# A hybrid encoder layer on eight cores: attention slots placed among the dense units by another weighting

## The diff under test

`_slots` walks over two stretches of the unit list. In each it hands out the attention slots so that the share of slots given out, each weighted with its key count, follows the share of the units' `COST` that has gone by. The second stretch runs from GA of part 0 (third pair) to DN of part 2 and holds slots 21 to 163. A unit without an entry in `COST` counts 8. The change gives every kind an entry. Gate and input projection units count 6 instead of 8, output projection units 4 instead of 8, down units 12 instead of 8, transposes 1 instead of 1.5; UP, BP, BS and PM keep their values. The operations and their order within the dense list and within the attention stay the same.

```diff
-COST = {"T1": 1.5, "T2": 1.5, "PM": 1, "BP": 4, "BS": 4}
+COST = {"T1": 1, "T2": 1, "PM": 1, "BP": 4, "BS": 4, "GA": 6, "GB": 6, "U": 6, "Q": 6, "K": 6, "V": 6, "O": 4, "UP": 8, "DN": 12}
```

## The computation

```python
h = rmsnorm(x) * g_pre_mix
u_pool, q, k, v = split(h @ w_in)            # 512 columns each; 8 heads of 64
y_pool = multiscale_pool(u_pool) @ w_br_pool
# stick-breaking attention, strictly causal, s < t:
#   A[t,s] = sigmoid(z_ts) * prod_{s<j<t} (1 - sigmoid(z_tj))
y_sb  = stick_breaking_attention(q, k, v) @ w_br_sb
gates = sigmoid(h @ w_gate + b_gate)         # 2 x 1024 columns
m     = (gates[:, :1024] * y_pool + gates[:, 1024:] * y_sb) @ w_out
x     = x + rmsnorm(m) * g_post_mix
h2    = rmsnorm(x) * g_pre_mlp
x     = x + rmsnorm(relu(h2 @ w_up)**2 @ w_down) * g_post_mlp
```

## Baseline

| | before |
|---|---|
| profiled execution, slowest core | 1257.02 us (span 1255.5 us) |
| spans of the eight cores | 1237.2 to 1255.5 us |
| mean granted TensorE clock, by core | 0.924 to 0.937 |
| TensorE matmul busy | 1051.0 us (84%) |
| VectorE busy | 698.1 us (56%) |
| ScalarE busy | 567.7 us (45%) |
| GpSimd busy | 404.1 us (32%) |
| DRAM | 173.62 MB read, 37.75 MB written |

### Profiler output for the unedited kernel

The page is one execution under the profiler, slowest core; times in us unless marked ns, Lnnn a source line. Parts: engine busy times, 40 slices in busy tenths (PEclk is TensorE's granted clock), DMA queues, the critical chain, the costliest instruction groups (busy, mean ns, idle before and its releaser), DMA issues.

```text
span 1255.5 us, 20533 instructions; the slowest of 8 cores (1237.2 to 1255.5 us)
## 1 busy us (share of the span) xinstructions
PE 1051.0 (84%) x6352; PEld 485.3 (39%) x6352; DVE 698.1 (56%) x984; ACT 567.7 (45%) x1009; POOL 404.1 (32%) x431
## 2 busy tenths in 40 slices
PE   1898478877999787976889999897699989949995
PEld 1443233433444333433434444343344434424442
DVE  2436845786674355478856636557667463263304
ACT  3555253655664334545465543354555442243210
POOL 0233235232343345422333334553233343200003
PEclk9999778987999988989889999899699999979998
DMA  8823189444486847932347554263123224823431
GB/s 219 215 57 71 26 220 193 192 100 103 101 183 120 153 106 175 274 132 101 101 102 179 158 147 139 100 253 134 34 101 135 86 75 114 313 85 111 158 135 68
DMA packets 29866, 171.67 MB, mean 137 GB/s; under 512 B 4288, under 2 KB 4288, under 8 KB 16192
## 3 DMA queue, kind: packets, MB, share of 16 engines
q1 hardware_dynamic: 23184, 129.32, 29.2%
q0 software_dynamic: 6576, 41.03, 19.8%
HBM read 173.62 MB, written 37.75 MB: 168 GB/s over the span
## 4 chain that ended last, share of the span: by engine, by line
PE 61%; DVE 17%; DMA 8%; issue 8%; ACT 3%; POOL 1%; DVEq 1%; SPq 0%; POOLq 0%; ACTq 0%
PE pd L449 18%; PE pd L454 13%; PE pd L431 6%; PE pt L387 4%; DVE RR L659 4%; PE pd L420 4%; PE pd L444 4%; DMA WS<-w_down 3%; DMA WS<-w_gb 3%; PE po L400 3%; PE pd L439 3%; PE pz L376 3%; PE pd L423 2%; DMA ATB<-x 2%; DVE ST L583 1%
## 5 line engine op out<-in xcount | busy, mean ns | idle before, releaser
L659 DVE TENSOR_TENSOR_SCAN RR<-pz,RR,MSK 128x512 f32<-128x512 f32 x192 | 235.6, 1269 | 152.0 <-ACT pz L487 149.8
L760 POOL TENSOR_TENSOR AA<-RR 128x1024 bf16<-128x1024 f32 (+3 forms) x160 | 266.2, 1664 | 5.7 <-DVE RR L659 0.6
L454 PE MATMUL pd<-WS,ATB 128*128 128x512 bf16 x1024 | 235.5, 386 | 12.4 <-DMA WS<-w_down 10.6
L449 PE MATMUL pd<-H,WS 128*128 128x512 bf16 x1024 | 236.0, 388 | 2.6 <-ACT H L517 2.5
L487 ACT ACTIVATE pz<-pz 128x512 f32<-128x512 f32 (+3 forms) x320 | 151.6, 514 | 139.2 <-PE pz L376 139.2
L718 DVE TENSOR_TENSOR ATB<-pd,HB 128x512 bf16<-128x512 f32 x128 | 88.1, 689 | 121.5 <-ACT HB L547 121.4
L431 PE MATMUL pd<-HT,WS 128*128 128x512 bf16 x512 | 130.6, 408 | 26.3 <-DMA WS<-w_gb 11.8
L454 PEld LDWEIGHTS pd<-WS,ATB 128*128 128x128 bf16 x1024 | 97.3, 99 | 132.4 <-issue 22.7
L494 ACT ACTIVATE AS<-pt 128x1024 bf16<-128x1024 bf16 (+3 forms) x160 | 144.0, 900 | 6.4 <-PE pt L387 6.4
L449 PEld LDWEIGHTS pd<-H,WS 128*128 128x128 bf16 x1024 | 98.2, 99 | 122.6 <-issue 12.2
L547 ACT ACTIVATE HB<-pd 128x512 f32<-128x512 f32 x128 | 76.4, 597 | 134.9 <-PE pd L449 129.8
(11 more groups left out here) (85 smaller groups left out, 967.8 us busy)
## 6 DMA issues: line engine op xcount, KB each, us to landing
WS<-wbf SPq DMA_DIRECT2D x54, 1024.0 KB, 5.0
wbf<-WS SPq DMA_DIRECT2D x22, 1024.0 KB, 8.4
WS<-wbf SPq DMA_DIRECT2D x20, 768.0 KB, 6.1
WS<-w_up POOLq DMA_DIRECT2D x12, 1024.0 KB, 8.8
WS<-w_down POOLq DMA_DIRECT2D x12, 1024.0 KB, 11.3
WS<-w_gb POOLq DMA_DIRECT2D x12, 768.0 KB, 9.8
X<-x SPq DMA_DIRECT2D x16, 512.0 KB, 9.0
out<-X SPq DMA_DIRECT2D x16, 512.0 KB, 8.3
```

The costliest lines, as they stand in the source:

```text
L449: i = e.matmul(bank(u), wblk(u, 8 * (a % 4) + k), H2[:, k, :], start=k == 0, stop=k == 7)
L454: i = e.matmul(bank(u), AT[:, 8 * (j % 4) + f, a * 128:(a + 1) * 128], wblk(u, 4 * f, 512), start=j % 4 == 0 and f == 0, stop=j % 4 == 3 a ...
L659: e.tensor_tensor_scan(out=r[:, hd, c0 + 1:513], data0=PZ[(2 * n + hd) % 3][:, c0:512], data1=MSK[:, 0:512 - c0], initial=1.0 if t["diag"] ...
L760: e.tensor_tensor(out=AA[n % 3][:, :, c0:512], in0=r[:, :, c0:512], in1=r[:, :, c0 + 1:513], op=ALU.subtract).then_inc(su_d, 1)
```

## Forecast, written ahead of the run

VectorE was taken to bound the output and input projections and the norm, TensorE or weight loads the rest. 7 us from moved slots and 2 us from filled weight waits took 1258 us to about 1249 us, range 1240 to 1260.

## On the chip

Faster: a run takes 1.0% less time than it did.

The kernel after the change took 1245.56 us (median of four runs; 1259.24 us before, four runs on the same chip), a ratio of 0.9896 with a 95% interval of 0.9871 to 0.9921, which is 13 us faster. The profiled execution took 1243.33 us; its cores' spans are 1228.7 to 1241.8 us, where before they were 1237.2 to 1255.5 us, and the mean granted clock is 0.929 to 0.938.

The account below looks back on a forecast made before the run.

Parts of the forecast that it names:

- The mechanism: VectorE bounds the input projections, output projection and norm behind it; TensorE or the weight load bounds the other stages.
- The prices of a slot: A full-width slot costs VectorE 2.5 us in stages it bounds, and TensorE roughly 1.2 us in a down stage.
- the net of moving slots: Output and input projections to down stages: 1.3 us on each of 8.7 slots, 11 us at most, taken as 7 us.
- The cut: From 11 to 7 us: waits behind scans (39.8 us) and second norm (37.3 us) lie partly at the start and in latencies.
- The 2 us for filled weight waits: Slots in the first down stage fill some of the 10.6 us that down stages wait for weights: 2 us gained.
- the gate slots are neutral: Slots moved out of the gate stages, 2 from each, bring neither gain nor loss.
- removing them from the first two gate stages returns nothing: In the first and second gate stages weights come late, so taking slots out gives no time back.
- The way to a slower kernel: Down stages: closer slots multiply score-matmul waits, 14 us new waits against 5 of gain, 1267 us; chance of slower 0.14.

## Review

### Why the prediction was right, and why the gain was larger than forecast

**The mechanism held, and it is the main cause.** An attention slot is a piece of background work: two scans on VectorE, a subtraction on GpSimd, up to 18 matmuls on TensorE. The forecast was that VectorE bounds the output and input projections with the norms behind them, so that a slot costs more there than beside the down projection, where TensorE is the limit. The traces before and after show it in two numbers, medians of the eight cores: 11 slots that left those stages shortened them by 27.3 us (203.1 to 175.8), 2.5 us a slot, and 16 slots that came to the down stages lengthened them by 20.5 us, 1.3 us a slot. With only the weights of the output, input and down projections changed, the kernel ran at 0.983 of its time before; with only those of the gates and the down projection changed, at 1.001. That VectorE's work sets the length of those stages was shown with no slot moved: halving every scan took 19.6 us from them, and leaving the pooling's sums out took 6.6 and 7.2 us from the two input projections. The second matters most, because the pooling is in no slot's chain, while shorter scans also shorten that chain.

**The prices of a slot came out, the higher one not for the forecast reason alone.** The forecast took 2.5 us from two scans of 1269 ns, and 1.2 to 1.3 us of TensorE work beside the down projection. The second is what was measured. The first is the right number with several parts in it. Not each microsecond of VectorE's work there is on the path: leaving 11 us of pooling sums out of each input projection stage gave back only six tenths of it. Against that, a slot holds VectorE longer than its scans: while GpSimd subtracts (1.9 us), operations of VectorE on SBUF data can stand still, 1.85 us where 0.16 us is usual. With the subtraction a quarter as wide VectorE was busy 30 us less with the same instructions, and the kernel took 1225.6 us. And TensorE's own time is in the 2.5 us: its matmul time in those stages fell by 18.1 us for the 11 slots, its idle time by 9.1 us. That is 1.6 us of matmul time a slot, where a slot in the down stages brought 1.2 us. On the slowest cores the granted clock was 0.77 to 0.90 in the first stages and 0.96 to 0.98 in a down stage, so the lower clock is probably part of the price; no run separates it.

The Trainium skill, "SBUF — State Buffer", section "Who interferes with whom", says that a VectorE instruction with two SBUF inputs contends with a GpSimd instruction that reads SBUF; by that rule, the trace agrees. It also says that one with at most one SBUF input, outside the two-port modes, does not; the scans, which read their scores from PSUM and the mask from SBUF, keep 1269 ns in every placement. A copy of 128 x 16 numbers with one SBUF input did stand (538 ns on average, 214 ns beside the narrow subtraction); whether it ran in such a mode the trace does not tell.

**The term that was mis-sized is the net of moving slots.** The forecast counted 8.7 slots, 11 us, and cut that to 7 us because the waits of TensorE for the scans and for the second norm seemed to leave no more. The placement moved 11 slots out of these stages, and 11 x (2.5 - 1.3) is 13 us, without a cut. The cut was the wrong step: the sum of those two waits did not fall (77 us before, 76 us after), and the stages still shortened by 27 us. The wait for the scans fell from 39.8 to 34.4 us, the wait for the norm rose from 37.3 to 41.6 us, and two thirds of the 27 us was matmul time. A wait is charged to what came last, so the total of one wait is no cap on a gain. The kernel gained 13 us where 9 us were forecast; the up stages gave 2.6 us that nothing in the forecast or in the runs explains.

**The 2 us for filled weight waits came, and new waits for scans took them back.** By the medians of the eight cores TensorE's wait for weights in the first down stage fell from 8.4 to 6.1 us, in all three from 11.7 to 8.2 us. In the same stages its waits for scans rose from 8.5 to 11.6 us. The measured 1.3 us a slot contains both.

**That the gate slots are neutral held for the kernel, but not stage by stage.** With the gates' and down projection's weights changed alone, the kernel's time stayed (ratio 1.001, 0.998 to 1.005). In the full change five slots left the gate stages and took 6.5 us with them, 1.3 us each; with the gates alone four slots left and the stages kept their length (244.7 and 244.3 us). The forecast that removing them from the first two gate stages returns nothing is therefore neither shown nor refuted.

**The way to a slower kernel opened only a little.** Slots closer together in the down stages could have made score matmuls wait for scans, 14 us in the forecast. The extra waits there were 3 us, and over the whole span these waits fell. In a down stage of 80 us VectorE was busy for 40; after the change it was 51 of 90. The third down stage paid most, 8.4 us for 5 slots, 1.7 us each.

### What to carry to other kernels

When background work is woven into a stream of stages by weights, price a piece of it in each stage by the engine that bounds that stage, and move pieces from where the price is high to where it is low; the count of pieces times the difference of the prices estimates the gain. Here stages with TensorE busy 56 to 76% and VectorE 72 to 82% of the time paid 2.5 us a piece on average (1.8 to 3.6 by stage). Stages with TensorE above 90% paid 1.0 to 1.3 us on average, up and down projections alike. Move first the pieces that have a price difference: the kernel that left the gates' weights alone ran at 0.983 of the time before (0.980 to 0.986), the full change at 0.990 (0.987 to 0.992), each against the kernel before on its own chip. What makes that difference was not shown; the stages' medians fell by the same 15 us in both.

### What the hardware showed that was not expected

GpSimd's subtraction, for which TensorE waited 0.9 us in all, took VectorE's time: VectorE's busy sum fell from 698.1 to 668.3 us when the subtraction covered a quarter of its columns. It shows as busy time of VectorE and not as a wait. Operations whose data all lie in SBUF can stand. The operation that adds up a norm's sums ahead of its root (128 x 1 and 128 x 2 numbers) took 873 ns on average with the full subtraction and 568 ns with the narrow one, and a step of the root 245 and 181 ns. They need not be short: a sum over 525 columns took 1.9 us beside a subtraction and 0.7 us without one. The scans, with their scores from PSUM, never changed. The same effect may be why VectorE's busy time fell by 7 us with the change itself: the operation ahead of the root alone went from 21.0 to 12.4 us. How many of GpSimd's operations ran beside it each time was not counted. The line after the change:

```profile
...
L583 DVE SCALAR_TENSOR_TENSOR ST<-ST 128x1 f32<-128x1 f32 (+1 forms) x24 | 12.4, 518 | 59.8 <-ACT JK L467 59.8
...
```
